# The left half of the output product around the turned sample result, and normed tiles turned half a step later

## The diff under test

Of the left half, the quarter with channels 4 to 7 (`output(p, 1)`) is made for tile 2 before the sample result is turned, for tile 3 behind the turn, and for tiles 0 and 1 later. Its weights are loaded ahead of the last page of values and split during the value steps (low part in two halves), the mix of those channels is split first. The sample's right half comes before the rest of its left half. `turn_normed(p)` stands half a tile to a tile later, between quarters, and that of the last tile behind the second MLP product instead of the first. VectorE's and ScalarE's programs follow; VectorE's `take_h2` is cut in two.

```diff
+        OUTS = [(1, 0), (2, 0), (0, 1), (0, 0), (3, 0), (1, 1), (2, 1), (3, 1), (4, 1), (4, 0)]
+        MIX = (4, 5, 6, 7, 0, 1, 2, 3)
+        def o_bank(p, g):
+            return ((5, 3), (2, 7), (4, 6), (1, 5), (0, 3))[p][g]
+        def o_taken(p):
+            return max(OUTS.index((p, g)) for g in range(2)) + 1
...
+        V_OUT = NB_G * (NPG + 2) - 5
+        MIX_AT = ((), (), (0,), (1, 2, 3), (4, 5))
...
# SyncE
-            for kind, s in PAGES[2:]:
+            for kind, s in PAGES[2:-1]:
                 load_pages(sp, kind, s)
             sp.wait_ge(pv_ps, NU)
-            for i in range(1, 4):
-                if i == 2:
-                    sp.wait_ge(spt_ps, NB_G * NJ)
+            sp.dma_start(four(out_raw[1]), w_out_piece(1)).then_inc(in_wo[1], 16)
+            load_pages(sp, *PAGES[-1])
+            sp.wait_ge(spt_ps, NB_G * NJ)
+            for i in range(2, 4):
                 sp.dma_start(four(out_raw[i]), w_out_piece(i)).then_inc(in_wo[i], 16)
...
# TensorE
+            def output(p, i):
+                t0, nr = TILES[OUT_TILES[p]]
+                g = int(i > 1)
+                if i == 2 and p >= 3:
+                    pe.wait_ge(h2_f, 1)
+                bank = o_bank(p, g)
+                if p == 1:
+                    pe.wait_ge(o_hi, i)
+                    pe.wait_ge(o_lo, i)
+                    pe.wait_ge(mix_lo, 8 if g else 4)
+                wH, wL = four(out_hi[i]), four(out_lo[i])
+                for k in range(4):
+                    kt = 4 * (i % 2) + k
+                    last = mm3(PS[:, bank * 512:(bank + 1) * 512], (h2H[:, kt, t0:t0 + nr], h2L[:, kt, t0:t0 + nr]),
+                               (wH[:, k, :], wL[:, k, :]), g == 1 and kt == 0, kt == KT - 1, skip=g == 0)
+                if i != 2:
+                    last.then_inc(o_ps, 1)
...
                     if i == NB_G - 1:
                         pe.wait_ge(pv_ev, NU)
                         sample_output(0, range(2))
+                        output(1, 1)
                     turn_result(i)
-            pe.wait_ge(pv_ev, NU)
+            output(2, 1)
             pe.wait_ge(yt_ev, 4 * NB_G)
...
             def turn_normed(p):
...
                 pe.wait_ge(x2s_ready, p + 1)
-                pe.wait_ge(o_ev, 2 * p + 2)
+                pe.wait_ge(o_ev, o_taken(p))
...
+            sample_output(1, range(KT))
             sample_output(0, range(2, KT))
-            sample_output(1, range(KT))
+            output(3, 1)
             for p in range(1, 5):
-                output(2 * p)
+                output(p, 2)
                 if p > 1:
-                    turn_normed(p - 1)
-                output(2 * p + 1)
-                if p == 1:
-                    turn_normed(0)
+                    turn_normed(p - 2)
+                output(p, 3)
+            turn_normed(3)
+            output(4, 1)
...
                 up_part(f, 1)
-                if f == 0:
+                if f == 1:
                     turn_normed(4)
...
# ScalarE
             for what, i in ORDER:
-                if what == "V" and i >= NB_G * (NJ + 1) - 3:
-                    for j in range(2):
-                        split_mix(2 * (i - NB_G * (NJ + 1) + 3) + j)
-                if (what, i) == ("F", NB_G - 1):
-                    split_out(1)
+                if what == "V" and i >= V_OUT:
+                    if i == V_OUT:
+                        act.wait_ge(zn_ev, 2)
+                        split_out(1)
+                    for n in MIX_AT[i - V_OUT]:
+                        split_mix(n)
+                if (what, i) == ("T", NB_G - 1):
+                    split_mix(6)
+                    split_mix(7)
...
             square_rows(0)
-            for p in range(1, 5):
-                split_h2(p - 1)
+            square_rows(1)
+            for p in range(2, 4):
+                split_hi(p - 2)
                 square_rows(p)
-                if p < 3:
-                    split_hi(p - 1)
+                split_h2(p - 2)
+            split_h2(2)
+            split_h2(3)
+            square_rows(4)
             split_h2(4)
...
# VectorE
+            def first_out_low(h):
+                dve.wait_ge(o_hi, 1)
+                c = slice(h * 1024, (h + 1) * 1024)
+                ins = tt(out_lo[1][:, c], out_raw[1][:, c], out_hi[1][:, c].bitcast(F32), SUB)
+                if h:
+                    ins.then_inc(o_lo, 1)
+            LOW_AT = (None, None, (0,), (1, 2), (3, 4))
...
-            out_low(1)
-            for j in range(6, 8):
-                mix_low(j)
+            for n in range(5, 8):
+                mix_low(n)
             out_low(2)
+            out_low(3)
...
+            def h2_low(p):
+                t0, nr = TILES[OUT_TILES[p]]
+                h = h2f[:, p % 2, :, 0:nr]
                 dve.wait_ge(h2_hi, p + 1)
                 tt(h2L[:, :, t0:t0 + nr], h, h2H[:, :, t0:t0 + nr].bitcast(F32), SUB).then_inc(h2_ready, 1)
-            for n in range(2):
+            for n in range(4):
                 take_output(n)
-            out_low(3)
             scale_rows(0)
-            for p in range(1, 5):
-                take_output(2 * p)
-                take_h2(p - 1)
-                take_output(2 * p + 1)
+            take_output(4)
+            for p in range(1, 4):
+                take_output(4 + p)
                 scale_rows(p)
-                if p == 2 or p == 3:
+                if p > 1:
+                    take_h2(p - 2)
+                    h2_low(p - 2)
                     split_lo(p - 2)
+            take_output(8)
+            take_h2(2)
+            h2_low(2)
+            take_h2(3)
+            take_output(9)
+            h2_low(3)
+            scale_rows(4)
             take_h2(4)
+            h2_low(4)
```

More of the change, by code:

```diff
@@ L1204, in sample_output @@
             def sample_output(g, ks):
-                bank = o_bank(g)
+                bank = o_bank(0, g)
                 for kt in ks:
@@ L1663, in split_out, with split_mix @@
                 f(out_hi[i], out_raw[i], ACT.Copy).then_inc(o_hi, 1)
-            def split_mix(j):
-                if j == 0:
+            def split_mix(n):
+                j = MIX[n]
+                if n == 0:
                     act.wait_ge(pv_ev, NU)
@@ L1671, in split_mix @@
                     act.wait_ge(spv_ps, NJ + 6)
-                if j == 2:
+                if n == 1:
                     act.wait_ge(spv_ps, NJ + 7)
@@ L1722, in split_hi @@
                 f(mlp_place(WH, q), mlp_place(Wraw, q), ACT.Copy).then_inc(w_hi, 1)
-            for j in range(6, 8):
-                split_mix(j)
             split_out(2)
@@ L1732, in square_rows @@
                 t0, nr = TILES[i]
-                act.wait_ge(o_ev, 2 * (p + 1))
+                act.wait_ge(o_ev, o_taken(p))
                 f(xs[0:nr, i, :], x2[0:nr, i, :], ACT.Square, accum_out=ssq[0:nr, i:i + 1]).then_inc(x2_ssq, 1)
@@ L2318, in take_turned_p, with mix_low @@
                 copy(PTr[n % 3][0:nk, :], PS[0:nk, 3 * 512:3 * 512 + 3 * 128]).then_inc(spt_ev, 1)
-            def mix_low(j):
-                if j == 0:
+            def mix_low(n):
+                j = MIX[n]
+                if n == 0:
                     dve.wait_ge(o_early, 4)
-                dve.wait_ge(mix_hi, j + 1)
+                dve.wait_ge(mix_hi, n + 1)
                 tt(h2L[:, j, 0:SEQ], mixT[:, j, 0:SEQ], h2H[:, j, 0:SEQ].bitcast(F32), SUB).then_inc(mix_lo, 1)
+            def first_out_low(h):
[4 more added lines that the diff above has]
+                    ins.then_inc(o_lo, 1)
             rwkv, norm = rwkv_steps(), rwkv_end()
+            LOW_AT = (None, None, (0,), (1, 2), (3, 4))
             for what, i in ORDER:
@@ L2366, in _ @@
                         take_turned_p(g, j)
-                    if g == NB_G - 1 and j >= NJ - 2:
-                        for n in range(2):
-                            mix_low(2 * (j - NJ + 2) + n)
                     if j == NPG:
                         invert_sums(g)
+                    if i - V_OUT in (0, 1):
+                        first_out_low(i - V_OUT)
+                    elif i > V_OUT:
+                        for n in LOW_AT[i - V_OUT]:
+                            mix_low(n)
             def out_low(i):
                 dve.wait_ge(o_hi, i)
-                if i > 1:
-                    dve.wait_ge(o_ps, 2)
+                dve.wait_ge(o_ps, OUTS.index((0, 1)) + 1)
                 tt(out_lo[i], out_raw[i], out_hi[i].bitcast(F32), SUB).then_inc(o_lo, 1)
-            out_low(1)
-            for j in range(6, 8):
-                mix_low(j)
+            for n in range(5, 8):
+                mix_low(n)
             out_low(2)
+            out_low(3)
             dve.wait_ge(in_resid, 16 * 5)
@@ L2394, in take_output @@
             def take_output(n):
-                p, g = n // 2, o_half(n)
+                p, g = OUTS[n]
                 t = OUT_TILES[p]
@@ L2399, in take_output @@
                 dve.wait_ge(o_ps, n + 1)
```

(2 more changed lines are left out.)

## The program it belongs to

```python
mix = jnp.concatenate([y_rwkv, y_att.astype(y_rwkv.dtype)], axis=-1)   # (rows, 1024)
x = x + mix @ lw['w_out']                                              # 1024 x 1024
h2 = rms_norm(x, lw['mlp_norm'])
x = x + jnp.square(jax.nn.relu(h2 @ lw['w_mlp_up'])) @ lw['w_mlp_down']
```

## Baseline

| What | Before |
|---|---|
| time, median of 3 (lowest to highest) | 995.18 us (994.64 to 1000.68) |
| span of the profiled execution | 995.2 us |
| busy TensorE, VectorE, ScalarE | 946.8 (95%), 449.1 (45%), 382.3 (38%) us |
| 490 to 527 us: TensorE busy, VectorE, ScalarE | 36.01, 19.24, 15.99 of 37 us, granted clock 1.00 |
| 527 to 545 us: the same | 15.34, 10.56, 8.63 of 18 us, granted clock 1.00 |
| 545 to 588 us: the same | 41.42, 23.66, 14.28 of 43 us, granted clock 1.00 |
| from one turn of a tile's 8 blocks to the next (560.70 to 569.79 us) | 9.09 us: the turn 0.79 us, then 36 products in 8.30 us, so 2.77 us for a quarter of 12 |
| `split_lo` (2048 columns), mean of 30 | 2.29 us (2.20 us from its start to the next start) |
| `take_h2` of the sample tile, both halves | 0.76 us |
| one MLP part pair (24 products of 288 columns, from 587.82 us on) | 3.16 us |

### Profiler output for the unedited kernel

How to read it: one execution, slowest core, us unless ns; L and a number is a source line. 1 busy time by engine, 2 the same in 40 slices (tenths; PEclk the granted TensorE clock), 3 DMA queues, 4 the chain that set the end, 5 groups by cost and what they waited for, 6 DMA issues and landing times.

```text
span 995.2 us, 21234 instructions
## 1 busy us (share of the span) xinstructions
PE 946.8 (95%) x8950; PEld 806.4 (81%) x8950; DVE 449.1 (45%) x809; ACT 382.3 (38%) x637; POOL 30.9 (3%) x61
## 2 busy tenths in 40 slices
PE   4999999989999898999898999999999999999998
PEld 4998999989877576666546899998777899987776
DVE  6544575737658645755536624321131333321312
ACT  5235436213232666755525425442111244431110
POOL 0000001114200000000000000000000000000000
PEclk9999999999999999899999999999999999999999
DMA  9212113211202685478977022221222432202222
GB/s 253 65 64 66 64 64 100 100 51 50 78 3 84 215 311 191 156 260 302 383 258 264 1 86 85 86 85 33 67 72 84 138 117 84 76 11 85 85 85 96
DMA packets 63849, 118.33 MB, mean 119 GB/s; under 512 B 5182, under 2 KB 33438, under 8 KB 63754
## 3 DMA queue, kind: packets, MB, share of 16 engines
q1 hardware_dynamic: 60938, 111.68, 33.5%
q0 software_dynamic: 2816, 5.29, 1.6%
HBM read 110.41 MB, written 6.54 MB: 118 GB/s over the span
## 4 chain that ended last, share of the span: by engine, by line
PE 86%; DVE 6%; ACT 3%; issue 2%; DMA 2%; SPq 0%; DVEq 0%; ACTq 0%
PE PS L803 18%; PE PS L804 17%; PE PS L805 17%; PE PS L960 7%; PE PS L1122 3%; PE PS L1390 3%; PE PS L1192 2%; PE PS L1144 2%; PE PS L831 2%; PE PS L1109 1%; PE PS L1228 1%; PE PS L1083 1%; PE PS L1100 1%; PE PS L1170 1%; PE PS L1329 1%
## 5 line engine op out<-in xcount | busy, mean ns | idle before, releaser
L2409 DVE TENSOR_TENSOR WL<-Wraw,WH 128x2048 fp32r<-128x2048 f32 x30 | 68.8, 2292 | 163.9 <-ACT WH L1722 163.9
L803 PE MATMUL PS<-h2H,WH 128*128 128x288 f32 x448 | 132.8, 296 | 0.0
L804 PE MATMUL PS<-h2L,WH 128*128 128x288 f32 x448 | 132.2, 295 | 0.0
L805 PE MATMUL PS<-h2H,WL 128*128 128x288 f32 x448 | 131.7, 294 | 0.0
L1722 ACT ACTIVATE WH<-Wraw 128x2048 fp32r<-128x2048 f32 x30 | 57.2, 1908 | 163.7 <-DMA Wraw<-in_w_mlp_down 141.1
L803 PE MATMUL PS<-WH,uH 128*128 128x512 f32 x256 | 101.4, 396 | 1.8 <-issue 1.8
L804 PE MATMUL PS<-WL,uH 128*128 128x512 f32 x256 | 99.8, 390 | 0.0
L805 PE MATMUL PS<-WH,uL 128*128 128x512 f32 x256 | 99.6, 389 | 0.0
L803 PEld LDWEIGHTS PS<-h2H,WH 128*128 128x128 f32 x448 | 83.9, 187 | 0.6 <-issue 0.6
L805 PEld LDWEIGHTS PS<-h2H,WL 128*128 128x128 f32 x448 | 84.4, 188 | 0.0
L804 PEld LDWEIGHTS PS<-h2L,WH 128*128 128x128 f32 x448 | 84.1, 188 | 0.0
(11 more groups left out here) (367 smaller groups left out, 1736.8 us busy)
## 6 DMA issues: line engine op xcount, KB each, us to landing
AR<-in_cache_kv SPq DMA_DIRECT2D x120, 384.0 KB, 4.9
Wraw<-in_w_mlp_down SPq DMA_DIRECT2D x16, 1024.0 KB, 5.1
Wraw<-in_w_mlp_up SPq DMA_DIRECT2D x14, 1024.0 KB, 5.4
W<-in_w_in SPq DMA_DIRECT2D x6, 1536.0 KB, 6.5
QK<-in_cache_kv SPq DMA_DIRECT2D x8, 384.0 KB, 5.6
AR<-in_x_prompt SPq DMA_DIRECT2D x4, 512.0 KB, 6.3
Wraw<-in_w_out SPq DMA_DIRECT2D x2, 1024.0 KB, 6.6
VQ<-in_x_prompt SPq DMA_DIRECT2D x4, 512.0 KB, 6.3
```

Of the source, the lines that this page charges most:

```text
L803: mm(out, lH, rH, start=start, stop=False, skip_group_check=skip)
L804: mm(out, lH, rL, start=False, stop=False, skip_group_check=skip)
L805: return mm(out, lL, rH, start=False, stop=stop, skip_group_check=skip)
L2409: tt(mlp_place(WL, q), mlp_place(Wraw, q), mlp_place(WH, q).bitcast(F32), SUB).then_inc(w_lo, 1)
```

## Expected

The prediction took TensorE to bound the kernel around the change. It summed 995.2 - 4.8 (old waits gone) + 4.0 + 4.6 (two new waits) = 999.0 us, with a range of 995.0 to 1001.5.

## Measured

The kernel now needs 0.82% more time.

The changed kernel takes 1002.73 us (median of 7 runs, 1001.80 to 1006.32) against 995.18 us before (7 runs, 994.01 to 1000.94). The ratio is 1.0082 with a 95% interval of 1.0062 to 1.0102: 0.8% slower, 7.55 us by the medians (6.2 to 10.2 us by the interval). The forecast was 999.0 us in a range of 995.0 to 1001.5.

The account below looks back on a forecast made before the run.

Parts of the forecast that it names:

- The old waits: From 522 to 620 us TensorE's four waits of 0.7, 1.2, 1.2 and 1.6 us were all expected gone: -4.8 us.
- The other danger: In the value steps, page and weight loads could collide and add a few microseconds, on the far side of the forecast.
- The first new wait: Before tile 0's right half, TensorE waits until VectorE takes the turned sample rows behind addition and scaling: about 4.0 us.
- The second new wait: Before the first MLP products, VectorE's chain of 14.5 us outlasts TensorE's 9.9 us of work: a wait of 4.6 us.
- a lower clock: Behind waits of 4 us the granted clock could fall, adding a few microseconds, on the far side of the forecast.

## Review

### Why the prediction was wrong

The prediction said: four old waits of TensorE vanish (-4.8 us), two new ones appear (+4.0 and +4.6 us), nothing else changes, 999.0 us. It came out at 1002.73 us. Below, "the stretch" is the time from TensorE's last turn of sample probabilities to VectorE's first low part of the MLP's activations, read from each kernel's trace: 72.32 us in the kernel before, 79.97 us in the changed one.

**The main cause of the outcome.** VectorE's new order makes TensorE stand still twice, 3.93 us before tile 0's right half and 4.47 us before the first MLP products, and the standing still halves the granted clock for a few microseconds behind each, which costs another 1.6 and 2.4 us. Taking both waits out, but for 0.7 us, by moving four steps in VectorE's program alone shortened the stretch from 79.97 to 68.02 us and brought the kernel from 0.8% slower to 0.4% faster than before (992.33 us, ratio 0.9956).

**The old waits: right.** The prediction let 1.6, 1.2, 1.2 and 0.7 us go. None is in the trace after; from 519 to 548 us, where three of them stood, TensorE is busy 29.00 of 29 us. That they were real gains is shown by the kernel with the new waits taken out: its stretch is 4.30 us below that of before, with 0.7 us of a wait still in it. The other danger that the prediction named, page and weight loads colliding in the value steps, did not cost TensorE a wait there.

**The first new wait: right, in cause and size.** The prediction said that VectorE takes the turned sample rows only behind the addition and the scaling of the product just ended, 4.0 us; the trace has 3.93. VectorE's timeline after the change:

```profile
551.71 0.69 DVE L2414 TENSOR_TENSOR VQ<-VQ,PS 128x512 f32<-128x512 f32 x1 [2.33 <-PE PS L811]
...
554.14 0.75 DVE L2441 TENSOR_SCALAR AR<-VQ,small 128x1024 f32<-128x1024 f32 x1
554.81 0.75 DVE L2451 TENSOR_TENSOR VQ<-PS,prm 128x256 f32<-128x256 f32 x2
```

The rows that L2451 takes were turned by 548.7 us (TensorE's L1312 at 548.02, 0.71 us long). With that one step put ahead of the addition in VectorE's program, the wait is gone and the stretch is 6.23 us shorter.

**The second new wait: right.** The prediction counted 14.5 us of VectorE's chain against 9.9 us of TensorE's work, 4.6 us. The chain began with the addition at 563.89 us and ended with the last taking of turned rows at 578.16 us, 14.3 us, and the wait was 4.47 us. Its first and last row in VectorE's timeline, and the product that followed in TensorE's:

```profile
563.89 0.69 DVE L2414 TENSOR_TENSOR VQ<-VQ,PS 128x512 f32<-128x512 f32 x1 [4.74 <-PE PS L811]
576.88 1.28 DVE L2451 TENSOR_TENSOR VQ<-PS,prm 128x512 f32<-128x512 f32 x2
```

```profile
578.26 0.58 PE L1335 MATMUL PS<-h2H,uL 128*128 128x288 f32 x1 [4.47 <-issue]
...
586.08 1.23 PE L1339 MATMUL PS<-h2H,uL 128*128 128x288 f32 x8
```

With VectorE's steps ahead of the MLP reordered and all else left, 0.7 us of this wait remained, so the chain was its cause.

**The step that failed: the products behind the waits were priced at the full clock.** The prediction held 4 us of waiting to cost 4 us, and put a lower clock on the far side of its range at "a few microseconds", outside the sum. In fact the clock costs as much as either wait. Behind the first wait the 12 products of tile 0's quarter took 4.44 us; with the wait filled by other products they took 2.86: 1.6 us. Behind the second, the first 40 MLP products took 7.82 us (578.26 to 586.08 above), against 5.43 us in the kernel with both waits out:

```profile
572.00 0.40 PE L1335 MATMUL PS<-h2H,uL 128*128 128x288 f32 x1 [0.73 <-DVE h2L L2460]
...
577.43 1.23 PE L1339 MATMUL PS<-h2H,uL 128*128 128x288 f32 x8
```

That is 2.4 us. Together it is 4.0 us, and filling both waits with 35 products that nobody reads shortened the stretch by 3.99 us and brought the kernel to 999.63 us. So the standing still is what lowers the clock, shown by a run in which no other engine's program and no product of the kernel was changed.

**The sum that was measured.** The four old waits are 1.57, 1.25, 1.19 and 0.74 us in the timeline, 4.75 together. -4.75 + 3.93 + 4.47 + 1.6 + 2.4 = +7.65 us; the stretch grew by 7.65 and the time by 7.55. That the terms meet to the hundredth is partly luck, for a wait costs slightly more than its idle time (below), the old ones as well as the new. 999.0 plus the missing 4.0 is 1003.0 us.

The Trainium skill, page "TensorE: Matmul & The Clock Gate", section "Part 1: The HAM clock gate (the "warmup" mystery)", says that TensorE's clock passes a gate that watches how busy the engine has been, with only two levels, 1.2 and 2.4 GHz, and that work releases it again. The traces agree: 0.43 us from product to product against 0.23, a granted clock of 0.50 or 1.00, and full clock again once it had worked on. By that rule each of the two waits should have carried a term for the clock in the sum.

**What a wait costs beyond its idle time.** Taking the first wait out shortened the stretch by 6.23 us, more than 3.93 us of idle time and 1.6 of clock. In that trace tile 0's right half starts 4.10 us earlier, since idle time is counted from the end of a product of 0.39 us and in a steady run the next starts after 0.23; and its 12 products take 2.72 us where behind the filled wait they take 2.86. That makes 5.82 us. The other 0.41 is the second wait, whose low clock cost 2.0 us there (7.41 us for the 40 products) instead of 2.4.

**What stays open.** What fixes the moment at which the clock falls, and with it whether the same wait costs 2.0 or 2.4 us more, is not shown.

### What to carry to other kernels

When a reordering makes the bounding engine wait, price the wait and then the work behind it at the low clock: here two waits of 3.93 and 4.47 us cost 4 us more than themselves, while behind the four waits of 0.7 to 1.6 us in the kernel before the granted clock stayed at 1.00. When products move, go through the other engines' programs for every buffer they release: the products' new order here was worth 0.4%, and four steps of VectorE placed too late hid it. To tell a wait's own cost from the clock's, fill the wait with products that nobody reads.

### What the runs showed of the hardware

The clock need not fall while TensorE stands still. Behind the first wait of 3.93 us it fell 0.7 us after work had resumed at 555.61 us, while in the second, of 4.47 us, it fell about 3.0 us into the wait, which began at 573.8 us (windows of the changed kernel, columns as in its windows above: TensorE's busy time comes first, the granted clock third from the end):

```profile
556.20:556.40 0.20, 0.20 (x2) 0.17 (x1) 0.15 (x1) 0.20 (x2) 0.00 (x0) 0.88 0.00 0
...
576.50:577.00 0.50, 0.00 (x0) 0.00 (x0) 0.50 (x2) 0.00 (x0) 0.00 (x0) 0.83 1.07 371
```

In the kernel in which VectorE was reordered for the second wait only, the first wait was as long (3.94 us, restart at 557.96 us), and the clock fell 1.3 us after the restart:

```profile
559.20:559.40 0.20, 0.20 (x2) 0.17 (x1) 0.20 (x2) 0.20 (x1) 0.00 (x0) 0.72 0.00 0
```

So the first products behind a wait can run at full rate, and the loss is found only by reading on.
